# Moving the last expert's down tile in 32 transfers of eight rows

### What does this kernel compute?

```python
# 272 tokens of width 1024; 64 experts, two per token
def hier_moe(h, w_rg, w_re, w_gate, w_up, w_down):
    ...
    gate = p_group * p_top / jnp.sum(p_top, axis=-1, keepdims=True)
    ...
    def expert_block(args):
        xe, e = args
        return (jax.nn.silu(xe @ w_gate[e]) * (xe @ w_up[e])) @ w_down[e]
    ...
    y = jnp.zeros_like(hf).at[tok_buf].add(yb * gate_buf[:, None].astype(yb.dtype))
    return y.reshape(B, L, D)

# in the block:
    h = h + hier_moe(rms_norm_2(h, norm_ffn[l]), ...)
    h = rms_norm_2(h, norm_final)
    return h[:, N_META:]
```

### What was edited?

The two transfers of the last down tile (tile 191, 128 rows x 2048 columns each) become 16 transfers of eight rows each, 32 in all, in the same order of halves and on the same queue. Rows here are partitions, and one row of a half is 8 KB. Each transfer adds 16 to its half's semaphore, so the two waits of TensorE ask for 16 times 15 more than before. The last up tile (tile 190) keeps its two transfers.

```diff
-        LAST_HALVES = {3 * NE - 2: ("xT_in", 16 * (len(ninth) + 2)), 3 * NE - 1: ("cols_in", 32)}
+        LAST_PARTS, LAST_ROWS = 16, 8
+        LAST_HALVES = {3 * NE - 2: ("xT_in", 16 * (len(ninth) + 2)), 3 * NE - 1: ("cols_in", 16 + 16 * LAST_PARTS)}
...
                     sp.wait_ge(S["gu_mm" if o % 3 < 2 else "down_mm"], o // 3 + 1)
+                if n == 3 * NE - 1:
+                    for o, name in ((0, LAST_HALVES[n][0]), (2048, e_in[s][0])):
+                        for r in range(0, P, LAST_ROWS):
+                            sp.dma_start(e_slot[s][r:r + LAST_ROWS, o:o + 2048], weights[n % 3][n // 3, r:r + LAST_ROWS, o:o + 2048]).then_inc(S[name], 16)
+                    return
                 if n in LAST_HALVES:
                     sp.dma_start(e_slot[s][:, 0:2048], weights[n % 3][n // 3, :, 0:2048]).then_inc(S[LAST_HALVES[n][0]], 16)
                     sp.dma_start(e_slot[s][:, 2048:4096], weights[n % 3][n // 3, :, 2048:4096]).then_inc(S[e_in[s][0]], 16)
...
             def arrived(n):
                 s, use = slot_and_use(n)
                 name, before = e_in[s]
-                pe.wait_ge(S[name], before + 16 * (use + (0 if use < 2 else 1 if s == 0 else 3 if s == 1 else 0)))
+                parts = LAST_PARTS - 1 if n == 3 * NE - 1 else 0
+                pe.wait_ge(S[name], before + 16 * (use + parts + (0 if use < 2 else 1 if s == 0 else 3 if s == 1 else 0)))
```

### Where does the old version spend its time?

The page is one execution under the profiler, slowest core; times in us unless marked ns, Lnnn a source line. Parts: engine busy times, 40 slices in busy tenths (PEclk is TensorE's granted clock), DMA queues, the critical chain, the costliest instruction groups (busy, mean ns, idle before and its releaser), DMA issues.

```text
span 2338.9 us, 38292 instructions
## 1 busy us (share of the span) xinstructions
PE 1953.3 (84%) x16711; PEld 1466.6 (63%) x16711; DVE 929.9 (40%) x1634; ACT 687.8 (29%) x1253; POOL 93.7 (4%) x112
## 2 busy tenths in 40 slices
PE   6999899999999999999999999666666576666666
PEld 4996567888787887999896466333333343333333
DVE  4446745444424236665666365322211111111111
ACT  4334435323414236554553322111111111111111
POOL 0011110000001011000200000000000000000000
PEclk9999999999999999999999999988888888888889
DMA  6306462221225224444530359999999999999997
GB/s 276 145 37 261 183 241 109 108 103 55 78 108 224 110 69 176 158 167 163 207 129 10 125 207 394 426 427 427 428 426 427 427 426 427 428 426 427 427 427 311
DMA packets 48006, 592.29 MB, mean 253 GB/s; under 512 B 5933, under 2 KB 6889, under 8 KB 12000
## 3 DMA queue, kind: packets, MB, share of 16 engines
q1 hardware_dynamic: 44416, 580.21, 60.5%
q0 software_dynamic: 2992, 8.57, 1.2%
q10 hardware_dynamic: 432, 1.06, 0.1%
HBM read 588.77 MB, written 1.05 MB: 252 GB/s over the span
## 4 chain that ended last, share of the span: by engine, by line
PE 48%; DMA 29%; DVE 6%; ACT 4%; issue 2%; POOL 0%; SPq 0%; DVEq 0%; ACTq 0%; POOLq 0%
DMA s_ring<-in_w_up 14%; PE bank L725 10%; PE bank L727 10%; PE bank L726 10%; DMA s_arena<-in_w_up 6%; PE bank L1454 5%; DMA s_xT<-in_w_up 4%; DMA s_hT<-in_w_up 3%; DVE s_ring_r L2399 2%; ACT s_arena_r L1690 2%; PE bank L1490 2%; DMA s_xT<-in_w_down 1%; PE bank L1441 1%; PE bank L1273 1%; PE bank L1496 1%
## 5 line engine op out<-in xcount | busy, mean ns | idle before, releaser
L725 PE MATMUL bank<-s_arena_r 128*128 128x256 f32 (+2 forms) x1858 | 603.5, 325 | 8.5 <-DVE s_hT_r L2404 3.9
L727 PE MATMUL bank<-s_arena_r,s_ring_r 128*128 128x256 f32 (+2 forms) x1514 | 499.4, 330 | 0.0
L1690 ACT ACTIVATE s_arena<-bank 32x256 f32<-32x256 f32 (+6 forms) x418 | 167.7, 407 | 1010.6 <-PE bank L1454 537.0
L726 PE MATMUL bank<-s_hT_r,s_arena_r 128*128 128x512 f32 (+2 forms) x1200 | 398.9, 332 | 0.0
L1454 PE MATMUL bank<-s_ring,s_arena 128*32 128x256 f32 x1952 | 272.3, 494 | 146.9 <-DMA s_hT<-in_w_up 39.4
L725 PEld LDWEIGHTS bank<-s_arena_r 128*128 128x128 f32 x1858 | 347.6, 187 | 46.4 <-issue 9.1
L2399 DVE TENSOR_TENSOR s_ring_r<-s_ring,s_arena_r 128x2048 fp32r<-128x2048 f32 (+3 forms) x120 | 247.8, 2076 | 273.7 <-ACT s_arena_r L1690 273.7
L727 PEld LDWEIGHTS bank<-s_arena_r,s_ring_r 128*128 128x128 f32 x1514 | 284.5, 188 | 28.9
L1454 PEld LDWEIGHTS bank<-s_ring,s_arena 128*32 128x32 f32 x1952 | 132.8, 141 | 222.7 <-issue 209.7
L1690 ACT ACTIVATE s_arena_r<-s_ring 128x2048 fp32r<-128x2048 f32 (+3 forms) x120 | 206.3, 1730 | 153.6 <-PE bank L727 123.6
L726 PEld LDWEIGHTS bank<-s_hT_r,s_arena_r 128*128 128x128 f32 x1200 | 225.0, 188 | 24.2 <-issue 0.5
(11 more groups left out here) (398 smaller groups left out, 2526.0 us busy)
## 6 DMA issues: line engine op xcount, KB each, us to landing
s_ring<-in_slabs SPq DMA_DIRECT2D x68, 2048.0 KB, 8.2
s_ring<-in_w_down SPq DMA_DIRECT2D x32, 2048.0 KB, 28.8
s_ring<-in_w_up SPq DMA_DIRECT2D x31, 2048.0 KB, 33.4
s_ring<-in_w_gate SPq DMA_DIRECT2D x30, 2048.0 KB, 33.5
s_arena<-in_w_gate SPq DMA_DIRECT2D x16, 2048.0 KB, 33.5
s_arena<-in_w_up SPq DMA_DIRECT2D x16, 2048.0 KB, 32.8
s_arena<-in_w_down SPq DMA_DIRECT2D x14, 2048.0 KB, 29.2
s_ring<-in_slabs SPq DMA_DIRECT2D x16, 1408.0 KB, 6.2
```

The costliest lines, as they stand in the source:

```text
L725: mm(out, w_hi_, x_hi_, start=start, stop=False, skip_group_check=skip)
L726: mm(out, w_hi_, x_lo_, start=False, stop=False, skip_group_check=skip)
L727: return mm(out, w_lo_, x_hi_, start=False, stop=stop, skip_group_check=skip)
L1690: return act.activation(out, in_, func, **kw)
```

### How long did it take before?

| what | value |
|---|---|
| time, median of 3 runs | 2343.5 us (2340.62 to 2344.46) |
| span of the profiled execution (its only time on record) | 2338.9 us |
| TensorE matmuls busy | 1953.3 us, 84% of the span |
| VectorE busy | 929.9 us, 40% |
| ScalarE busy | 687.8 us, 29% |
| read from HBM | 588.77 MB |
| rate of the DMA engines from about 1400 us on | 426 to 428 GB/s in nearly every slice, busy share 0.9 or more |
| matmuls and DMA in the chain that ended last | 48% and 29% of the span |

### What was predicted before the run?

The prediction took the kernel's end to be bound by its weight stream. It added 4.95 us for doubled shares on eight engines, and a little for added completions, to 2343.5 us: 2348.6 us, between 2342.0 and 2352.5.

### Did it help?

The kernel needs nearly the same time, 0.45% more.

The changed kernel takes 2351.87 us (2351.21 to 2355.66) against 2343.5 us before (2340.62 to 2344.46); each is the median of five executions. The ratio is 1.0045, with a 95% interval of 1.0034 to 1.0056: slower by 0.45%. The profiled execution has a span of 2349.8 us against 2338.9 us, so 10.9 us have to be found in the two traces.

The account below looks back on a forecast made before the run.

Parts of the forecast that it names:

- Nothing of the stream ahead of this tile changes.: Weight stream before the last down tile: claimed unchanged, with the last gate tile in at 2317.18 us.
- Eight rows are carried by eight engines, always the same, and each gets twice its share: 4.95 us.: Last down tile: if late engines are among the eight, its second half lands 4.95 us later, at 2331.95.
- the 4.95 us of the term: Forecast delay of the last down tile's second half, from eight engines each carrying twice their share.
- the doubled share: Last down tile: each of eight engines carries twice its share of the rows and finishes 4.95 us later.
- A tail of about 12 us that the change doesn't touch.: From TensorE's start on the second down half to the kernel's end: about 12 us, claimed unchanged.
- 32 issues take about 12 us and cost nothing.: Issuing the small transfers, 0.38 us apart: ends near 2308.5 us while late engines are on earlier tiles; no visible cost.
- The most there is to win is 0.59 us.: TensorE's wait for the second half of the last down tile, 0.59 us, claimed as the largest possible gain.

### Why was the prediction wrong?

The forecast was slower, 2348.6 us with a range of 2342.0 to 2352.5. It was slower, and the median of 2351.87 us lies within the range, but the size was wrong: 5.1 us were forecast and 8.4 us lie between the medians (10.5 us by the ratio, 10.9 us between the two profiled spans). That the median falls inside the range is owed to the range's width; most of the path by which the time was lost wasn't in the forecast.

**The main cause.** Eight of the sixteen DMA engines carry each of the 32 small transfers. Where in SBUF they write, while other engines are at work on the gate and up tiles of the last expert, lowers the rate of the busy engines to little more than half. That slows tiles that were issued earlier and on which TensorE waits first. In the changed kernel a busy engine had 15.3 to 16.2 GB/s from 2310 to 2320 us, against 26.2 before. With the rows of each transfer four apart and only rows 0 to 63 moved, in 16 small transfers, a busy engine kept 26.1 GB/s and the kernel was as fast as before (ratio 1.0001, 0.9991 to 1.0010); with only rows 64 to 127 moved, as many transfers and bytes on as many engines, it had 13.8 GB/s and the kernel took 1.0040 of the time (1.0026 to 1.0054). Crossing source and target showed that it is the target in SBUF: 25.8 GB/s and 0.9995 with rows 0 to 63 written, 13.6 GB/s and 1.0026 with rows 64 to 127 written. Adjacent target rows, which the change has, add to this: they had the low rate already in 2308 to 2310 us, when by the order of the transfers rows 0 to 63 were being written (17.7 GB/s for a busy engine, against 26.2 with the rows four apart). That the engines hinder each other because two or more of them write the same group of partitions fits all of this, but is argued, not shown.

The Trainium skill, "SBUF — State Buffer", section "Door 1: The DMA port swizzle", says that SBUF takes DMA writes through 16 ports of eight partitions each, rows 0 to 63 through the even eight and rows 64 to 127 through the odd eight; the Trainium skill, "DMA: Bandwidth & Descriptors", section "The descriptor swizzle", says that in a transfer of 128 rows every engine writes one port of its own, engines 0 to 7 those of rows 0 to 63. If the small transfers run on engines 0 to 7, one row each in their order, then by these pages the engines stay on their own ports with rows 0 to 63 spread four apart and enter those of the other eight with rows 64 to 127; the measured halving (26.1 to 13.8 GB/s) agrees. Which row goes to which engine is an assumption here, and no trace names the engines or the ports.

**Step by step.**

- *"Nothing of the stream ahead of this tile changes."* This is the step that failed. It looked at the order of issue only. But the engines don't keep step (before the change some were done with everything by 2316 us and the last at 2326), so the early ones write rows of the last tile while the late ones are still on tiles before it, and the runs showed that this slows the tiles before it. The last gate tile let TensorE start at 2319.82 us instead of 2317.18, the second half of the up tile, not waited for before, at 2326.92, and the turn of the hidden values came at 2328.47 instead of 2324.59: 3.9 of the 9.0 us by which the second down half was late were spent before TensorE asked for any of the down tile.
- *Eight rows are carried by eight engines, always the same, and each gets twice its share: 4.95 us.* The count is right: 32 transfers left 256 completion writes where two had left 32. That they are always the same eight, and some of the late ones among them, is not shown directly, but fits the end: from 2330 to 2334 us only two engines' worth of data still moved (49 to 53 GB/s in all). The remaining 5.1 of the 9.0 us are 4.3 us of longer waits for the two down halves and 0.9 us of slower first-half products (1.93 us against 1.07). That is near the 4.95 us of the term, but the doubled share and the lowered rate act on the same packets and were not measured apart, so the nearness proves nothing. With 16 transfers of 16 adjacent rows each, on sixteen engines and without a doubled share, the kernel still lost 0.21% (0.11% to 0.31%) of the 0.45%.
- *A tail of about 12 us that the change doesn't touch.* This too was wrong, by less. It took 13.7 us instead of 11.9. TensorE had waited, its granted clock was 0.50 (the lower level, 1.2 GHz) where it had been 1.00, and the last products and the combination took 1.93 and 2.61 us instead of 1.07 and 1.56: 1.9 us, which were not in the sum.
- *32 issues take about 12 us and cost nothing.* They took 22.5 us (2296.44 to 2318.94), because single ones were held for up to 2.38 us. The last one began at 2318.47, while an engine still had in hand a 16 KB packet (2318.02 to 2318.94), which neither the last up tile nor the last down tile has; so the latest engines came to the tile when it was all issued, and nothing shows that the issues cost time. But it was not tried by itself. The number of transfers and completions as such is ruled out up to 16 transfers: on rows 0 to 63, four apart, they were free.
- *The most there is to win is 0.59 us.* No run contradicts it: even with half of the tile left out and rows 0 to 63 moved, the kernel gained nothing that its interval shows (0.9991 to 1.0010, so a gain of up to 2 us would not have been seen).

That the whole loss comes from rows lying side by side within a transfer, a first idea after the result, fell: with rows four apart on both sides the kernel took 1.0048 of the time before (1.0030 to 1.0066), and with rows adjacent in SBUF alone or in HBM alone 1.0052 and 1.0044. How much of the loss of the changed kernel the adjacent rows bring, and how much rows 64 to 127, stays open: no run moved adjacent rows of one half alone.

### What carries over to other kernels?

Cutting a full tile of 128 rows by rows into small transfers brought the rate of a busy DMA engine from 26.2 down to about 16 GB/s here, and while earlier tiles were under way the damage fell on them, and the consumer waits for them first. If a tile is to arrive in parts, cut it by columns and keep all 128 rows in each part, as the kernel before did with its two halves, at 26.1 GB/s for a busy engine; more than two column parts were not tried. When a DMA share looks high, divide: GB/s over 16 times the share gives the rate of a busy engine. A fall of that number (26 to 14 GB/s here) tells of engines that are occupied and held back, where the share alone says that all is well.

### What did the runs show of the hardware that was not expected?

- Where in SBUF some engines write can halve the rate of all busy engines: 26.1 against 13.8 GB/s with rows 0 to 63 or rows 64 to 127 as the target. The packets of the tiles under way grew with those of the small transfers, although their own transfers were unchanged: with the rows four apart from 613 to 1210 ns for 16 KB and from 311 to 597 ns for 8 KB. The same does not hold for the source: reading rows 64 to 127 instead of 0 to 63 left the rate at 25.8 GB/s.
- Small transfers of eight rows four apart cost nothing when they wrote rows 0 to 63, and 0.40% when they wrote rows 64 to 127. With the target rows side by side the low rate was there for rows 0 to 63 too.
- The DMA engines run apart by about two tiles at the end of a long stream: before the change some had finished everything near 2316 us, and about seven were at work until 2326 us, 10 us or twice the 4.95 us of a tile at full load. It is this gap that lets a late-issued tile hinder earlier ones.
- SyncE issued the first 17 of the 32 small transfers 0.34 us apart, but later single ones took up to 2.38 us, while earlier tiles were still under way, and all 32 took 22.5 us, 0.70 us each on average.
